# Both attentions' P x V products over four groups of 32 output rows in place of two

## The chip, the cores and the metric

The kernel runs on the eight cores of one Trainium2 chip. Each core computes 32 of the 256 output tokens and reads everything else that it needs, all weights included, from memory by itself; the cores exchange nothing. The time is the device time of the slowest core in microseconds (us). The profile was taken in one further execution; its rows are of core 0, the slowest one, unless a core is named.

## What is computed

One layer of an encoder with two attentions and a mixture of experts, for 272 tokens (16 of them learned "meta" tokens) of width 2048. The parts that matter here are the two products of attention weights with values and what follows them:

```python
a = p[:, 0] - lam * p[:, 1]                       # differential attention: 8 heads, two softmaxes each
o_da = jnp.einsum('bhqk,bkhe->bqhe', a, v)        # values of width 128 a head
o_da = rms_norm(o_da, da_out_norm_g) * (1.0 - lam_init)      # over the 128 of each head
y_da = o_da.reshape(B, L, 1024) @ w_branch_da
...
o_na = einsum('bhqj,bjhd->bqhd', p_win, v_nb) + einsum('bhqm,bmhd->bqhd', p_meta, vm)   # 16 heads of width 64
y_na = o_na.reshape(B, L, 1024) @ w_branch_na
mixed = sigmoid(gate_da) * y_da + sigmoid(gate_na) * y_na
h = h + mixed @ w_out
h = h + peer_ffn(rms_norm(h), w_query, sub_keys, expert_u, expert_v)
```

`peer_ffn` looks up 16 experts for each of 8 heads and each token, so it gathers 128 rows of 16 KB a token.

## The kernel before

**Weights.** All projections read 128 chunks of 1 MB (128 x 2048 float32) in one fixed order, `ORDER`, through a ring of 8 slots, `w_slot`. SyncE (SP) requests chunk n at line 302 as soon as `chunk_used` says that TensorE is done with chunk n-8. The order is: 24 chunks for k and q, 24 for `gate_da` and `v` in threes, then `gate_na` 0 and 1, then `kv_na` 0 to 15 with one `gate_na` chunk behind every second one up to `gate_na` 7, then `gate_na` 8 to 15, 16 branch chunks, 16 of the output projection and 16 of the experts' query. So `kv_na` 5 is chunk 57 counted from 0, `gate_na` 4 is 58, `kv_na` 6 is 59, and `branch_da` 7 is 87.

**How a chunk is used.** Chunks of `k`, `v` and `kv_na` are needed at more precision than one pass gives: ScalarE (ACT) rounds half a chunk to `w_hi` (line 426), VectorE (DVE) subtracts it from the chunk to `w_lo` (line 630), and TensorE (PE) makes three products into the accumulator `kv` (lines 952 and 957). There are three buffers for each. The other chunks are used by `grouped` (line 936): the stationary operand is 32 tokens wide, and the array's four groups of 32 columns, g = 0 to 3, take a quarter of the chunk each, so that the result stands in four groups of 32 rows in PSUM ("core row" = 32 g + token). A name such as `128*32` in a row means a stationary operand of 128 rows and 32 columns.

**P x V of the differential attention.** `values_da` stands in TensorE's order behind the products of `kv_na` 5. The transposed attention weights are `pt` (keys x head-in-group c x key tile n x 128 columns, which are 4 blocks j = 2 g + s of 32 tokens: head half g, softmax s). The values are `v_a`, `v_b`, `v_c` (key tiles of 128, 112 and 32 keys, by 1024). Each head's output of 32 x 128 is the sum of six products (two softmaxes by three key tiles). Before, heads 4 g + c go to output rows 32 g, for g = 0 and 1, at columns 128 c of the PSUM bank `mid`. All six products of a head follow each other, and all four heads of a group, so that 48 products in a row make two runs of 24 to the same group of rows. TensorE then goes on with `gate_na` 4 and `kv_na` 6.

**The norm behind it.** ACT squares `mid` (line 533), DVE sums (757), ACT makes the reciprocal root (406 and 408) and DVE scales (760 and 764) into `o_s`. In both engines' orders this stands between the splittings of `kv_na` 5 and those of `kv_na` 6: ACT cuts one half chunk between the square and the root. `pv_da_done`, `o_da_sq`, `o_da_var`, `o_da_rstd` and `o_da_out` are the semaphores. GpSimd (POOL) also waits for `pv_da_done` before it clears `z` (347) and writes the selection tables (355).

**P x V of the neighbourhood attention.** At `gate_na` 13 (line 1147), 16 products of 32 x 64 go to rows 64 to 127 of `mid`; DVE copies them to `o_s` (789). Then `o_s` is transposed (`turn_rows("O", o_s)`) to `o_t`, and the branch projections read `o_t` as stationary operand, 32 columns at a time.

**Experts.** GpSimd gathers 128 expert rows (2 MB) at a time into five slots (line 384); DVE takes dot products (914) and TensorE spreads tokens (1231) and sums (1241), 32 times. The first gather needs the routing, which starts when the eighth query chunk has been used.

## Time and profile before

| | |
|---|---|
| time, median of 3 runs | 644.52 us (644.22 to 646.31) |
| profiled execution, span of core 0 (first to last instruction) | 642.0 us |
| spans of the eight cores | 633.0 to 642.0 us |
| TensorE (PE) busy | 458.8 us, 71% |
| VectorE (DVE) busy | 218.5 us, 34% |
| ScalarE (ACT) busy | 125.5 us, 20% |
| DMA engines, mean over the span | 320 GB/s, 205.71 MB |

The span ends with the last instruction; the measured time of a run is some 2.5 us longer (644.5 against 642.0). Busy shares are averages over stages with different limits. So the profile is read by stretches: the table of 40 slices first, then windows of a few microseconds with the rate of the transfers beside the engines, then the chain of work that ended last, and the single instructions where two of these meet. "Granted clock" is TensorE's, as a share of 2.4 GHz.

### The profile page before, as it was taken

What the parts mean: (1) busy time and instruction counts of PE and PEld (TensorE: products, weight loads), DVE (VectorE), ACT (ScalarE), POOL (GpSimd) and SP (SyncE); (2) the same over time, 40 slices, a digit from 0 to 9 for tenths busy, and PEclk for the clock granted to TensorE, in tenths of its full rate; (3) what the DMA queues carried; (4) which work ended last, traced back from release to release, by engine and by line L of the source; (5) the groups of instructions that cost most, each with busy time, mean ns of one, the idle gap of its engine ahead of it and who ended that gap; (6) DMA issues with size and microseconds to landing.
All of it is one profiled execution on the core that took longest, in us unless ns stands there. A gap on an engine that the chain in (4) does not pass through costs nothing.

```text
span 642.0 us, 5903 instructions; the slowest of 8 cores (633.0 to 642.0 us)
## 1 busy us (share of the span) xinstructions
PE 458.8 (71%) x2418; PEld 210.4 (33%) x2418; DVE 218.5 (34%) x307; ACT 125.5 (20%) x220; POOL 57.6 (9%) x69
## 2 busy tenths in 40 slices
PE   2779984999999989765566655772866656565655
PEld 1446552665655556420010002221322212121211
DVE  4412222633349066540000001147442433334343
ACT  5312123232265065420000003001100000000000
POOL 1330000000000050000000003020111111111110
PEclk9889998889999988985656557555565655655656
DMA  8999999999999959999999999989999999999994
GB/s 241 309 319 339 325 332 337 340 336 328 341 326 329 332 197 300 333 338 335 331 333 335 336 339 336 336 278 303 335 329 342 336 332 324 343 337 338 329 341 166
DMA packets 26667, 205.71 MB, mean 320 GB/s; under 512 B 4240, under 2 KB 5136, under 8 KB 6032
## 3 DMA queue, kind: packets, MB, share of 16 engines
q1 hardware_dynamic: 21888, 138.23, 64.9%
q0 software_dynamic: 4752, 67.11, 31.4%
q8 instruction: 19, 0.31, 0.2%
q14 instruction: 8, 0.07, 0.0%
HBM read 205.06 MB, written 0.26 MB: 320 GB/s over the span
## 4 chain that ended last, share of the span: by engine, by line
DMA 48%; PE 34%; DVE 9%; SPq 4%; issue 2%; ACT 2%; POOL 0%; DVEq 0%; POOLq 0%; ACTq 0%
DMA w_slot<-in_weights 29%; DMA uv_slot<-in_experts,expert 19%; PE kv L952 11%; PE kv L957 6%; DVE junk L914 4%; PE side L936 3%; PE kv L1231 3%; PE mid L1084 2%; PE mid L1241 2%; PE mid L972 2%; SPq L308 2%; SPq L311 1%; DVE w_lo L630 1%; PE kv L936 1%; ACT w_hi L426 1%
## 5 line engine op out<-in xcount | busy, mean ns | idle before, releaser
L914 DVE CUSTOM_DVE_ANT_0 junk<-uv_slot,kv 128x2048 f32<-128x2048 f32 x32 | 73.2, 2287 | 116.0 <-DMA uv_slot<-in_experts,expert 104.2
L630 DVE TENSOR_TENSOR w_lo<-w_slot,w_hi 128x1024 fp32r<-128x1024 f32 x64 | 76.9, 1222 | 101.7 <-ACT w_hi L426 101.4
L952 PE MATMUL kv<-w_hi,tok_hi 128*128 128x512 f32 (+1 forms) x192 | 67.9, 437 | 30.3 <-ACT w_hi L426 23.3
L426 ACT ACTIVATE w_hi<-w_slot 128x1024 fp32r<-128x1024 f32 x64 | 66.3, 1054 | 107.4 <-DMA w_slot<-in_weights 90.5
L952 PE MATMUL kv<-w_hi,tok_lo 128*128 128x512 f32 (+1 forms) x192 | 64.5, 419 | 0.0
L1241 PE MATMUL mid<-uv_slot,z 128*32 128x512 f32 x256 | 61.5, 1055 | 1.3 <-ACT z L613 1.3
L957 PE MATMUL kv<-w_lo,tok_hi 128*128 128x512 f32 (+1 forms) x192 | 58.7, 416 | 3.0 <-DVE w_lo L630 2.9
L1231 PE MATMUL kv<-xp,sel_high 96*128 96x512 f32 x64 | 31.2, 634 | 39.2 <-DVE dot L914 39.2
L952 PEld LDWEIGHTS kv<-w_hi,tok_hi 128*128 128x128 f32 (+1 forms) x192 | 36.0, 198 | 58.8 <-issue 40.9
L1231 PE MATMUL kv<-xp,sel_low 96*128 96x512 f32 x64 | 32.3, 654 | 31.0 <-DVE dot L914 31.0
L384 POOL DMA_INDIRECT uv_slot<-in_experts,expert x31 | 29.4, 949 | 181.0 <-PE mid L1241 146.4
L936 PE MATMUL kv<-w_slot,m_t 128*32 128x512 f32 x128 | 29.8, 1032 | 17.8 <-DMA w_slot<-in_weights 17.1
L936 PE MATMUL kv<-w_slot,o_t 128*32 128x512 f32 x128 | 26.9, 936 | 20.9 <-DMA w_slot<-in_weights 20.3
L952 PEld LDWEIGHTS kv<-w_hi,tok_lo 128*128 128x128 f32 (+1 forms) x192 | 37.7, 196 | 11.4
L957 PEld LDWEIGHTS kv<-w_lo,tok_hi 128*128 128x128 f32 (+1 forms) x192 | 36.4, 192 | 15.2 <-DVE w_lo L630 4.8
L609 ACT ACTIVATE act_t<-dot 128x1 f32<-128x1 f32 x32 | 6.5, 203 | 174.4 <-DVE dot L914 174.4
L1231 PEld LDWEIGHTS kv<-xp,sel_high 96*128 96x128 f32 x64 | 17.3, 298 | 69.5 <-DVE dot L914 66.7
L1182 PE MATMUL kv<-w_slot,x_t 128*32 128x256 f32 x256 | 27.9, 586 | 14.5 <-DMA w_slot<-in_weights 14.4
L1231 PEld LDWEIGHTS kv<-xp,sel_low 96*128 96x128 f32 x64 | 18.1, 313 | 58.2 <-DVE dot L914 55.2
L936 PE MATMUL side<-w_slot,tok_f 128*32 128x512 f32 x256 | 34.5, 642 | 1.9 <-DMA w_slot<-in_weights 1.9
L365 POOL CAST xp<-x_cut 32x512 fp32r<-32x512 f32 x8 | 5.7, 716 | 155.3 <-ACT x_cut L576 154.7
L1182 PEld LDWEIGHTS kv<-w_slot,x_t 128*32 128x32 f32 x256 | 9.3, 152 | 29.5 <-DMA w_slot<-in_weights 21.9
(204 smaller groups left out, 288.0 us busy)
## 6 DMA issues: line engine op xcount, KB each, us to landing
w_slot<-in_weights SPq DMA_DIRECT2D x128, 1024.0 KB, 18.9
hid<-in_hid SPq DMA_DIRECT2D x4, 544.0 KB, 11.4
uv_slot<-in_experts,expert POOLq DMA_INDIRECT x31, 24.7
gain<-in_gain SPq DMA_DIRECT2D x1, 256.0 KB, 14.6
h_own<-in_h_own SPq DMA_DIRECT2D x1, 256.0 KB, 14.7
out_h<-out_sb SPq DMA_DIRECT2D x1, 256.0 KB, 2.0
rpb<-in_rpb SPq DMA_DIRECT2D x1, 224.0 KB, 14.8
alibi<-in_distance SPq DMA_DIRECT2D x1, 136.0 KB, 8.9
```

What stands on the lines that cost most here:

```text
L308: sp.dma_start(tile[:], a[name]).then_inc(const_in, 16)
L384: pool.indirect_dma_start(uv_of(i)[:], None, a["experts"], bass.IndirectOffsetOnAxis(ap=expert[:, wave, u:u + 1], axis=0)) \
L426: act.activation(w_hi[i % SPLITS][:], w_slot[n % RING][:, first:first + 1024], ACT.Copy).then_inc(ev["hi_ready"], 1)
L630: dve.tensor_tensor(w_lo[i % SPLITS][:], w_slot[n % RING][:, first:first + 1024], w_hi[i % SPLITS][:].bitcast(F32), ALU.subtract).then_inc ...
L914: dve.tensor_tensor_reduce(junk[:], uv_of(i)[:, 0:D], kv[:], 1.0, 0.0, ALU.mult, ALU.add, dot[:, i:i + 1]).then_inc(ev["dot_done"], 1)
L936: ins = pe.matmul(bank[g * OWN:(g + 1) * OWN, :], lhs, w[:, g * GC:(g + 1) * GC], start=first, stop=last, skip_group_check=True)
L952: pe.matmul(kv[0:size, base + 512 * h:base + 512 * (h + 1)], tok[:, k, first:first + size], hi[:, 512 * h:512 * (h + 1)], start=k == 0 and ...
L957: ins = pe.matmul(kv[0:size, base + 512 * h:base + 512 * (h + 1)], tok_hi[:, k, first:first + size], lo[:, 512 * h:512 * (h + 1)], start=F ...
L972: ins = pe.matmul(mid[g * OWN:(g + 1) * OWN, 0:256], tok_f[:, k, 1, :], w[:, 1024 * c + 256 * g:1024 * c + 256 * (g + 1)], start=k == 0, s ...
L1182: ins = pe.matmul(query[wave][g * OWN:(g + 1) * OWN, :], x2_t[:, k % 4, k // 4 * OWN:(k // 4 + 1) * OWN], w[:, 1024 * c + 256 * g:1024 * c ...
L1231: ins = pe.matmul(kv[:, g * GC:(g + 1) * GC], pair, xp[:, g * GC:(g + 1) * GC], start=True, stop=True)
L1241: ins = pe.matmul(mid[g * OWN:(g + 1) * OWN, :], z[:, i % Z_RING, OWN - 1 - u:2 * OWN - 1 - u], uv_of(i)[:, D + g * GC:D + (g + 1) * GC], ...
```

## The change

The output rows of both P x V products are laid out anew. `mid` now has the differential attention in columns 0 to 255 and the neighbourhood attention in columns 256 to 511, each over all 128 rows. Of the differential heads, group r of 32 rows holds heads 2 r and 2 r + 1 (b = 0, 1) at columns 128 b. The loops are turned inside out as well: for each b, for each of the six terms, the four groups r follow one another, so that four products in a row go to four groups. The number of products is the same (48 and 16), and so is each one's shape. The neighbourhood heads follow the same scheme (4 heads a group, columns 256 + 64 x (2 b + s)).

What reads the results follows: the square, the sum, the two scalings and the copy work on 128 x 256 where they worked on 64 x 512, and the branch projections take their 32 columns of `o_t` from other places in the same number of products. The order of the 1024 attention features, and so the weights, stay.

```diff
--- before.py
+++ after.py
@@ -228,7 +228,7 @@
         pt = place("pt", [P, 4, 3, P])
         at_o = cursor[0]
         o_s, o_sq = place("o_s", [P, GC]), place("o_sq", [P, GC], at=at_q + GC * 4)
-        o_var, o_ln, o_rstd = (place(n, [P, 4]) for n in ("o_var", "o_ln", "o_rstd"))
+        o_var, o_ln, o_rstd = (place(n, [P, 2]) for n in ("o_var", "o_ln", "o_rstd"))
         n_var, n_ln, n_rstd = (place(n, [P, 16]) for n in ("n_var", "n_ln", "n_rstd"))
         p_na = place("p_na", [P, 4, NA_KEYS])
         n_max, n_neg, n_sum, n_inv = (place(n, [P, 4]) for n in ("n_max", "n_neg", "n_sum", "n_inv"))
@@ -530,10 +530,10 @@
 
 
             act.wait_ge(ev["pv_da_done"], 1)
-            act.activation(o_sq[0:64, :], mid[0:64, :], ACT.Square).then_inc(ev["o_da_sq"], 1)
+            act.activation(o_sq[:, 0:256], mid[:, 0:256], ACT.Square).then_inc(ev["o_da_sq"], 1)
             cut_high(1)
             act.wait_ge(ev["o_da_var"], 1)
-            rsqrt(o_ln[0:64, :], o_rstd[0:64, :], o_var[0:64, :], P, ev["o_da_ln"], ev["o_da_rstd"])
+            rsqrt(o_ln[:], o_rstd[:], o_var[:], P, ev["o_da_ln"], ev["o_da_rstd"])
             cut_high(len(CUTS) - cuts[0])
 
 
@@ -754,14 +754,14 @@
 
 
             dve.wait_ge(ev["o_da_sq"], 1)
-            dve.tensor_reduce(o_var[0:64, :], o_sq[0:64, :].rearrange("p (h e) -> p h e", e=P), AX.X, ALU.add).then_inc(ev["o_da_var"], 1)
+            dve.tensor_reduce(o_var[:], o_sq[:, 0:256].rearrange("p (h e) -> p h e", e=P), AX.X, ALU.add).then_inc(ev["o_da_var"], 1)
             dve.wait_ge(ev["o_da_rstd"], 1)
-            by_head = o_s[0:64, :].rearrange("p (h e) -> p h e", e=P)
-            dve.tensor_tensor(by_head, mid[0:64, :].rearrange("p (h e) -> p h e", e=P),
-                              o_rstd[0:64, :].unsqueeze(2).broadcast_to([64, 4, P]), ALU.mult).then_inc(ev["o_da_scaled"], 1)
+            by_head = o_s[:, 0:256].rearrange("p (h e) -> p h e", e=P)
+            dve.tensor_tensor(by_head, mid[:, 0:256].rearrange("p (h e) -> p h e", e=P),
+                              o_rstd[:].unsqueeze(2).broadcast_to([P, 2, P]), ALU.mult).then_inc(ev["o_da_scaled"], 1)
             dve.wait_ge(ev["o_da_scaled"], 1)
             dve.wait_ge(ev["og_ready"], 1)
-            dve.tensor_tensor(by_head, by_head, o_gain[0:64, :].unsqueeze(1).broadcast_to([64, 4, P]), ALU.mult).then_inc(ev["o_da_out"], 1)
+            dve.tensor_tensor(by_head, by_head, o_gain[:].unsqueeze(1).broadcast_to([P, 2, P]), ALU.mult).then_inc(ev["o_da_out"], 1)
             cut_low(len(CUTS) - cuts[0])
 
 
@@ -786,7 +786,7 @@
             dve.wait_ge(ev["pn_inv"], 1)
             dve.tensor_tensor(p_na[:], p_na[:], n_inv[:].unsqueeze(2).broadcast_to([P, 4, NA_KEYS]), ALU.mult).then_inc(ev["pn_normed"], 1)
             dve.wait_ge(ev["pv_na_done"], 1)
-            dve.tensor_copy(o_s[64:P, :], mid[64:P, :]).then_inc(ev["o_na_out"], 1)
+            dve.tensor_copy(o_s[:, 256:512], mid[:, 256:512]).then_inc(ev["o_na_out"], 1)
             sigmoid(gate2, ev["gate2_exp"], ev["gate2_den"], ev["gate2_ready"])
 
 
@@ -1074,15 +1074,16 @@
 
             def values_da():
 
-                for g in range(2):
-                    for c in range(4):
-                        h = 4 * g + c
-                        terms = [(s, n, v, size) for s in range(2)
-                                 for n, (v, (_, size)) in enumerate(((v_a, TILE_A), (v_b, TILE_B), (v_c, TILE_C)))]
-                        for i, (s, n, v, size) in enumerate(terms):
+                values = [(s, n, v, size) for s in range(2)
+                          for n, (v, (_, size)) in enumerate(((v_a, TILE_A), (v_b, TILE_B), (v_c, TILE_C)))]
+                for b in range(2):
+                    for i, (s, n, v, size) in enumerate(values):
+                        for r in range(GROUPS):
+                            h = 2 * r + b
+                            g, c = h // 4, h % 4
                             j = 2 * g + s
-                            ins = pe.matmul(mid[g * OWN:(g + 1) * OWN, c * P:(c + 1) * P], pt[0:size, c, n, j * OWN:(j + 1) * OWN],
-                                            v[0:size, h * P:(h + 1) * P], start=i == 0, stop=i == len(terms) - 1,
+                            ins = pe.matmul(mid[r * OWN:(r + 1) * OWN, b * P:(b + 1) * P], pt[0:size, c, n, j * OWN:(j + 1) * OWN],
+                                            v[0:size, h * P:(h + 1) * P], start=i == 0, stop=i == len(values) - 1,
                                             skip_group_check=True)
                 ins.then_inc(ev["pv_da_done"], 1)
 
@@ -1140,11 +1141,13 @@
                     pe.wait_ge(free_of("PN"), TURN["PN"] // 2 + 1)
 
                     pe.wait_ge(ev["o_da_out"], 1)
-                    for c in range(4):
-                        for g in range(2):
-                            for s in range(2):
+                    for b in range(2):
+                        for s in range(2):
+                            for r in range(GROUPS):
+                                g, c = r // 2, 2 * (r % 2) + b
                                 j, h = 2 * g + s, 8 * g + 2 * c + s
-                                ins = pe.matmul(mid[(2 + g) * OWN:(3 + g) * OWN, (2 * c + s) * DH:(2 * c + s + 1) * DH],
+                                first = 2 * P + b * P + s * DH
+                                ins = pe.matmul(mid[r * OWN:(r + 1) * OWN, first:first + DH],
                                                 pt_na[0:NA_KEYS, c, j * OWN:(j + 1) * OWN], v_na[0:NA_KEYS, h * DH:(h + 1) * DH],
                                                 start=True, stop=True, skip_group_check=True)
                     ins.then_inc(ev["pv_na_done"], 1)
@@ -1155,10 +1158,10 @@
             pe.wait_ge(free_of("O"), TURN["O"] // 2 + 1)
 
             pe.wait_ge(ev["kv_na_out"], 2)
-            for name, bank, g0 in (("branch_da", y_da, 0), ("branch_na", y_na, 2)):
+            for name, bank, c0 in (("branch_da", y_da, 0), ("branch_na", y_na, 2)):
                 for k in range(KC // 2):
-                    g, c = g0 + k // 4, k % 4
-                    grouped(name, k, o_t[:, c, g * OWN:(g + 1) * OWN], bank, k == 0, k == KC // 2 - 1)
+                    r, c = k // 2, c0 + k % 2
+                    grouped(name, k, o_t[:, c, r * OWN:(r + 1) * OWN], bank, k == 0, k == KC // 2 - 1)
 
             pe.wait_ge(ev["m_ready"], 1)
             turn_rows("M", m_1)
```

TensorE's order around the differential product, the last of the 48 before, with `gate_na` 4 (slot 51) and the first products of `kv_na` 6 behind them:

```order
L1084 MATMUL mid<-v_a,pt 32x128
L1084 MATMUL mid<-v_b,pt 32x128
L1084 MATMUL mid<-v_c,pt 32x128
L936 MATMUL side<-w_slot_51,tok_f 32x512 x4
L952 MATMUL kv<-w_hi_59,tok_hi 112x512 x2
```

and the same place now:

```order
L1085 MATMUL mid<-v_a,pt 32x128 x4
L1085 MATMUL mid<-v_b,pt 32x128 x4
L1085 MATMUL mid<-v_c,pt 32x128 x4
L936 MATMUL side<-w_slot_51,tok_f 32x512 x4
L952 MATMUL kv<-w_hi_59,tok_hi 112x512 x2
```

Each row is now four products of one key tile, to four groups; there are 12 such rows (two b by two softmaxes by three tiles) where there were 48 of one product each. Nothing moves past them.

VectorE's order at the norm, where the splitting of `kv_na` 5 (slot 50) ends and that of `kv_na` 6 (slot 52) begins:

```order
 L630 TENSOR_TENSOR w_lo_61<-w_slot_50,w_hi_58 128x1024
-L757 TENSOR_REDUCE o_var<-o_sq 64x4
-L760 TENSOR_TENSOR o_s<-mid,o_rstd 64x512
-L764 TENSOR_TENSOR o_s<-o_s,o_gain 64x512
+L757 TENSOR_REDUCE o_var<-o_sq 128x2
+L760 TENSOR_TENSOR o_s<-mid,o_rstd 128x256
+L764 TENSOR_TENSOR o_s<-o_s,o_gain 128x256
 L630 TENSOR_TENSOR w_lo_62<-w_slot_52,w_hi_59 128x1024
```

No instruction moves; three change their shape, and each has 256 columns where it had 512. On ScalarE the same holds:

```order
-L533 ACTIVATE o_sq<-mid 64x512
-L426 ACTIVATE w_hi_59<-w_slot_52 128x1024
-L406 ACTIVATE o_ln<-o_var,eps 64x4
-L408 ACTIVATE o_rstd<-o_ln 64x4
+L533 ACTIVATE o_sq<-mid 128x256
+L426 ACTIVATE w_hi_59<-w_slot_52 128x1024
+L406 ACTIVATE o_ln<-o_var,eps 128x2
+L408 ACTIVATE o_rstd<-o_ln 128x2
```

The cut of `kv_na` 6 (`w_hi_59`) keeps its place between the square and the root. SyncE's and GpSimd's orders are the same as before.

## Rows read from the trace of the kernel before

**Rows 1.** The page: rate of the transfers in 40 slices of 16.05 us

```profile
GB/s 241 309 319 339 325 332 337 340 336 328 341 326 329 332 197 300 333 338 335 331 333 335 336 339 336 336 278 303 335 329 342 336 332 324 343 337 338 329 341 166
```

**Rows 2.** Windows of core 0: stretch, length, busy by engine, granted clock, DMA share, GB/s

```profile
190.00:211.00 21.00, 19.70 (x90) 12.01 (x89) 16.93 (x15) 11.77 (x16) 0.00 (x0) 1.00 1.00 333
...
205.00:220.00 15.00, 15.00 (x91) 9.28 (x88) 2.67 (x3) 2.12 (x2) 0.00 (x0) 1.00 0.99 338
220.00:225.00 5.00, 5.00 (x36) 2.66 (x33) 0.00 (x0) 0.00 (x0) 0.00 (x0) 1.00 0.85 295
225.00:230.00 5.00, 2.52 (x15) 1.04 (x14) 3.50 (x5) 3.82 (x6) 4.44 (x7) 0.98 0.63 229
230.00:235.00 5.00, 5.00 (x16) 3.62 (x16) 3.58 (x4) 2.23 (x3) 3.90 (x3) 0.68 0.19 48
...
220.00:255.00 35.00, 32.52 (x153) 19.79 (x151) 20.42 (x19) 17.61 (x19) 8.35 (x9) 0.89 0.77 250
...
300.00:400.00 100.00, 58.58 (x310) 10.60 (x314) 5.55 (x8) 6.03 (x12) 5.73 (x8) 0.57 1.00 334
```

**Rows 3.** The same window on the cores with the least and the most traffic

```profile
core 3: us, PE busy (x) PEld busy (x) DVE busy (x) ACT busy (x) POOL busy (x), PEclk, DMA share, GB/s
220.00:255.00 35.00, 32.52 (x151) 19.92 (x151) 20.74 (x19) 17.62 (x20) 8.32 (x9) 0.88 0.76 247
...
core 6: us, PE busy (x) PEld busy (x) DVE busy (x) ACT busy (x) POOL busy (x), PEclk, DMA share, GB/s
220.00:255.00 35.00, 32.53 (x159) 19.89 (x158) 21.60 (x19) 18.46 (x20) 10.34 (x9) 0.93 0.82 270
```

**Rows 4.** SyncE's requests of chunks, in order of time: start, length, what

```profile
210.96 0.33 SPq L302 DMA_DIRECT2D w_slot<-in_weights  x1
...
226.17 0.33 SPq L302 DMA_DIRECT2D w_slot<-in_weights  x1
...
233.43 0.33 SPq L302 DMA_DIRECT2D w_slot<-in_weights  x1
```

**Rows 5.** Chain of work that ended last, in order of time: start, length, what

```profile
210.93 14.20 PE mid L1084 x96
...
229.73 1.16 PE kv L957 x2
230.89 1.71 PE kv L952 x4
232.60 0.81 PE kv L957 x2
...
263.84 1.30 DVE v_na L769
...
283.49 21.20 DMA w_slot<-in_weights
...
430.08 1.98 PE kv L1182 x16
```

**Rows 6.** Instructions in order of time, with the idle time before one and who ended it

```profile
205.02 1.06 ACT L426 ACTIVATE w_hi<-w_slot 128x1024 fp32r<-128x1024 f32 x1 [1.06 <-DMA w_slot<-in_weights]
...
224.16 0.14 PEld L1084 LDWEIGHTS mid<-v_a,pt 128*32 128x32 f32 x2 [0.20 <-issue]
...
225.15 0.59 ACT L533 ACTIVATE o_sq<-mid 64x512 f32<-64x512 f32 x1 [17.21 <-PE mid L1084]
...
227.15 0.68 DVE L760 TENSOR_TENSOR o_s<-mid,o_rstd 64x512 f32<-64x512 f32 x1 [0.69 <-ACT o_rstd L408]
```

**Rows 7.** Chain again, the two smaller attention products of the neighbourhood: start, length, what

```profile
271.92 1.52 PE turn L1129 x32
...
280.53 1.04 PE mid L1147 x26
```

**Rows 8.** The windows' view of 271.7 to 273.2 us, where those scores run

```profile
271.70:273.20 1.50, 1.50 (x39) 1.50 (x35) 0.00 (x0) 0.00 (x0) 0.00 (x0) 0.50 1.02 360
```

**Rows 9.** Group by form, a 128 x 256 operation of VectorE: busy us, mean ns

```profile
L836 DVE TENSOR_TENSOR cand<-top 128x256 f32<-128x256 f32 x2 | 0.8, 406 | 0.0
```

**Rows 10.** In order of time: TensorE at the second branch chunk

```profile
285.45 0.30 PEld L936 LDWEIGHTS kv<-w_slot,o_t 128*32 128x32 f32 x8 [0.56 <-DMA w_slot<-in_weights]
```

## The prediction, made before the changed kernel was run

> **What bounds the kernel now.** I began with the 40 slices. The rate of the transfers lies between 326 and 341 GB/s from the third slice on almost everywhere, at the end of the weights as in the gathers, and the stretch of 300 to 400 us gives 334 GB/s at a DMA share of 1.00 with TensorE busy for 58.6 of 100 us [rows 1, 2]. So the transfers are the bound, and the engines matter only where they make the transfers pause. The slices show two such places: the one of 197 GB/s with its neighbour of 300, and 278 with 303 at the seam between weights and gathers [rows 1]. The first is the place of this change.
>
> The windows show the pause in detail. Up to 220 us the rate is 338; then it is 295, 229 and 48 GB/s in three stretches of 5 us. Over 220 to 255 us it is 250, against 334 in the undisturbed stretch [rows 2]. The lost bytes are worth 35 x (1 - 250/334) = **8.8 us**. On the other cores it is the same pause: with 336 for the usual rate, core 3 lost 35 x (1 - 247/336) = 9.3 us and core 6 35 x (1 - 270/336) = 6.9 us [rows 3].
>
> Its cause is in the requests. A chunk is asked for when TensorE has used the one eight before it. There is a request at 210.96, the next at 226.17, the one after at 233.43 [rows 4]. Between the first two lies the whole P x V block, 14.20 us from 210.93 [rows 5]. Before it, TensorE had been at the front of the arrivals: at 205.02 ACT had waited 1.06 us for a half of `kv_na` 5 to land [rows 6]. So the queue was nearly full at 211 us, and it ran dry about 12 us later. The chain of waits passes through TensorE, ACT and DVE up to 283.5 us and only then through transfers, but its first long wait there, 21.20 us from request to landing [rows 5], says that the queue held that much work when TensorE came. From about 240 us on it is the transfers that set the end, not the engines that the chain names there.
>
> A second account of the loss goes by landings. `kv_na` 5 lands at 205.02 [rows 6], and `branch_da` 7, thirty chunks later, at 283.49 + 21.20 = 304.69 [rows 5]; the last query chunk, forty further, lands at 430.08 [rows 5]. The forty take 125.39 us, 3.135 each. At that pace thirty take 94.0; they took 99.7. That is **5.7 us** lost. It is less than the bytes say, since a landing is that of a chunk's last piece: bytes of later chunks are already moved when a chunk counts as landed, and the pause lets the late pieces catch up. What the end of the kernel gains lies between the two.
>
> **The change part by part.** *The differential products.* 48 products take 14.20 us, 0.887 us for each triple of key tiles. The last matmuls of a triple and the next triple's loads are 0.20 us apart with nothing to wait for but issue [rows 6], at each step to or from the 32-key tile. Now four products of one tile go to four groups in a row. The nearest row with four groups is the neighbourhood's scores: 16 products of 112 columns took 1.52 us [rows 7], at half the clock [rows 8], so one round of four took 0.38 us. Scaled to 128 columns and the full clock that had held until 229.7 us this is 0.38 x 128/112 / 2 = 0.22 us a round, and 12 rounds take 2.6 us. That is the lower end. If each round costs what a single product did, so that the steps between tiles cost as much as now, the four triples of rounds take 4 x 0.887 = **3.6 us**. The upper end is the overlap of two groups only, as in the neighbourhood's P x V: 26 of 32 matmul records (13 of 16 products, of 64 columns) in 1.04 us [rows 7], 0.080 a product; doubled for 128 columns, 48 of them take 7.7 us. I take 3.6, since the shape and the steps between tiles are those of the block itself, and the four-group row shows that rounds of four keep the array streaming. The block ends 10.6 us earlier than now; 6.5 at the upper end, 11.6 at the lower.
>
> The row's 0.20 us gap stands at the step between key tiles of 112 or 128 rows and of 32 rows. The Trainium skill ("TensorEngine Tiling (Array Packing)", Key Properties) says that a change of tiling mode drains the engine. By that rule the gaps stay, but between rounds, 7 of them instead of 31, as the 3.6 assumes; without it the block would be 2.6.
>
> One rule speaks against the overlap. The scores' row took 1.52 us for 16 products with 32 loads, all of 128 rows [rows 7], which leaves no room for loads that wait. The Trainium skill ("TensorE: Matmul & The Clock Gate", Part 3: Packing small matmuls) says that a weight load overlaps matmuls in flight only where the row groups differ, and here they are the same. By the rule, with its figure of columns over 1.2 GHz a load, 96 loads would add 2.6 us, an estimate, and the block would take 6.2. I go by the row.
>
> *The norm behind it.* From the end of the block at 225.13 to the first `w_lo` product of `kv_na` 6 at 229.73 TensorE has 1 us of `gate_na` 4 and some of `w_hi` and else waits [rows 5]. In that time ACT squares (0.59 us), cuts a half chunk, takes the root, and DVE scales twice for 0.68 us each before it splits [rows 6]. On 128 x 256 a DVE operation takes 0.406 us [rows 9], so the two save 0.55 us together; the square saves up to 0.3. The sum is hidden behind ACT's cut. In all about 0.8 us earlier, and 0.5 if the square stays.
>
> *The requests.* The one of 226.17 moves to 226.2 - 10.6 = 215.6, and the one of 233.43 to 233.4 - 10.6 - 0.8 = 222.0. The queue that now runs dry about 12 us after the request of 210.96 gets two chunks in that time, 6.3 us of work, and then TensorE, which needs under 3 us for a `kv_na` chunk at full clock where one takes 3.135 to come, catches up. So **the pause goes**, even with the block at 7.7 us all but a part of it. This is why the block's 10.6 us does not come back whole: only the pause does, 5.7 us by landings and 8.8 by bytes. I take **7.0**, between the two. The late pieces that the pause let catch up have nearly two hundred microseconds to fall behind again, so part of the difference returns.
>
> *What is late next.* `kv_na` ends by landings instead of by TensorE: 263.84 [rows 5] becomes about 253. The neighbourhood attention behind it takes 283.5 - 263.8 = 19.7 us on ACT, DVE and TensorE, so it ends at about 273. The second branch chunk, for which TensorE waits at 285.45 [rows 10], would land at 278.5. So nothing new waits. The gathers follow in step: the first comes from the routing of the first query half, whose last chunk lands earlier by the same amount.
>
> *The neighbourhood products and the copy.* 16 products save at most 1.3 us in 280 to 282 and the copy 0.3. Transfers are full at that time, and TensorE waits for a chunk right after [rows 10], so this is worth nothing; if that cover were gone, 1.6. *GpSimd's* clearing and tables start 10.6 us earlier and are read only after the weights: nothing. The branch projections have as many products as before. SyncE's order is the same; each request behind 210.96 waits for less.
>
> The sum: span 642.0 - 7.0 = 635.0. The median of the runs is 2.5 us above the profiled span, so the time is 644.5 - 7.0 = **637.5 us**. The two accounts of the loss give 638.8 and 635.7.
>
> **The rivals.** *A part of the pause stays.* If rounds overlap only as two groups do (7.7 us), the requests come at 219.7 and 226.1. The second is as late as the first is now, with one chunk more in the queue, so the transfers are short for about 3 us, and a refill with one or two chunks at a time is slow, as now. That leaves 3 to 4.5 us of gain: 640 to 641.5. For it speaks that no row shows this shape in four groups; against it the scores' row.
>
> *No gain.* Either the products don't overlap at all, because the four groups hold operands of the same rows or write the same bank, and the block stays near 14.2. Or the lost bytes are no loss: cores share the memory, and after the pause a core might move faster to make up for it. Either gives 643 to 646. Against the first: the scores write one bank from four groups. Against the second: the rate after the pause is 334, no more than before it [rows 2].
>
> *Slower.* TensorE is now at the front of the arrivals from about 235 us on and waits a little at each chunk. If the granted clock then falls to half and stays there, as it is 0.57 on average at 300 to 400 us with TensorE busy 59% [rows 2], a half of `kv_na` takes up to 2.5 us (1.71 + 0.81 us [rows 5]), a chunk 5 where one comes in 3.1. Ten chunks and four `gate_na` chunks of 2 take about 60 us from 216, to 276 to 280, and the neighbourhood attention ends at about 297, 14 us later than now. The queue's 21 us would be used up before the branch chunks are asked for: another pause, of some 3 us above today's loss, 647.5 us. It decides once half clock holds for more than some two thirds of that stretch. Against it: from 190 to 211 us TensorE worked at the same front on the same chunks, with waits, and the clock was 1.00 [rows 2]; and the half clock at 229.7 was over by 233.4, with the engine fully busy. The Trainium skill ("TensorE: Matmul & The Clock Gate", HAM oscillation) describes a kernel that falls to half speed in each wait for a transfer; here the waits would be far shorter than in that stretch of 300 to 400.
>
> *More than the bytes.* All cores stop pausing at once, and the cores' spans come closer: below 635.5.
>
> **How the numbers follow.** The forecast (635.7 to 639.7) has 0.71; a part of the pause stays 0.13; no gain 0.09; slower 0.04; more than the bytes 0.03. The range takes the forecast and most of the second case: 635.6 to 641.2. A measurement of this kernel tells a change of 0.3%, 1.9 us, from none. Faster by more than that: 0.71 + 0.13 + 0.03 = 0.87; within it: 0.09; slower: 0.04.
>
> **What would show it.** Right: the P x V block takes 3 to 5 us; the requests behind 211 come at about 215.5 and 221 to 222; the window of 220 to 255 us shows over 325 GB/s in place of 250; `kv_na` ends near 253; the last query chunk is done near 423 to 425 instead of 432; the gathers take as long as before. Wrong: a block over 7 us (no overlap), a low rate in 220 to 240 with a short block (another cause of the pause), half clock through `kv_na` with requests that come late, or a new pause at 265 to 300 or at the seam to the gathers that gives the time back.

## The result and the profile after

The changed kernel takes **639.91 us** (median of 14 runs, 637.94 to 646.69), against 644.40 for 14 runs of the kernel before. The ratio is 0.9952, with a 95% interval of 0.993 to 0.9974: a gain of 3.1 us, between 1.7 and 4.5. The forecast had 7.0. In some executions the cores of one half of a chip were granted a lower clock (about 0.70 in place of 0.73) and took longer; the ratios, and the means over all executions below, leave these out (the medians of all 14 lie 4.5 us apart), and on the second chip below, where cores 4 to 7 ran so in nearly every execution, only cores 0 to 3 are compared. The profiled execution has a span of 638.1 us on its slowest core (before 642.0); the mean over the eight cores goes from 638.8 to 634.6, 4.2 less.

The page of the changed kernel: the span, and the rates in 40 slices of 16 us. The "seam" below is the place, at about 415 to 430 us, where the weights end and the gathers of expert rows begin.

```profile
span 638.1 us, 5903 instructions; the slowest of 8 cores (627.6 to 638.1 us)
...
GB/s 226 310 319 335 332 334 339 329 333 334 339 339 340 317 342 335 336 343 335 333 336 341 334 340 329 329 116 301 327 344 334 340 343 341 342 338 340 339 342 188
```

The slice of 197 GB/s in [rows 1] is now 342. But the seam slice, the 27th, has gone from 278 to 116. The rest of this document is about the half of the gain that is missing, and this line is where it first shows.

The first place first. The chain of waits, from the end of the differential attention:

```profile
211.60 3.75 PE mid L1085 x96
215.65 1.05 ACT w_hi L426
217.15 0.44 DVE o_s L760
217.61 0.42 DVE o_s L764
218.03 1.34 DVE w_lo L630
...
225.80 17.51 DMA w_slot<-in_weights
...
257.20 1.30 DVE v_na L769
...
273.05 24.03 DMA w_slot<-in_weights
297.12 1.98 PE kv L936 x8
```

Against [rows 5]: the P x V block takes 3.75 us in place of 14.20, the two scalings 0.44 and 0.42 in place of 0.68 each, and `kv_na` ends at 257.20 in place of 263.84. Its chunks now come from a wait for a landing (17.51 us from request to landing), not from TensorE. The block's own rows, in order of time (start, us, engine, line, operands), show one triple of rounds and the start of the next:

```profile
211.53 0.43 PE L1085 MATMUL mid<-v_a,pt 128*32 128x128 f32 x8
...
211.77 0.40 PE L1085 MATMUL mid<-v_b,pt 112*32 112x128 f32 x8
...
212.10 0.42 PE L1085 MATMUL mid<-v_c,pt 32*32 32x128 f32 x8
...
212.45 0.43 PE L1085 MATMUL mid<-v_a,pt 128*32 128x128 f32 x8
```

From 211.53 to 212.45 is 0.92 us for twelve products, where a triple of three had taken 0.887. The weight loads of the block show where the gaps are: one stands before each round on the 32-key tile and before the round behind it, seven in the whole block, 0.20 us each as before, and none stands between the tiles of 128 and 112 keys:

```profile
211.66 0.24 PEld L1085 LDWEIGHTS mid<-v_b,pt 112*32 112x32 f32 x8
212.10 0.15 PEld L1085 LDWEIGHTS mid<-v_c,pt 32*32 32x32 f32 x8 [0.20 <-issue]
```

The requests behind the one at 210.9, in order of time on SyncE:

```profile
216.36 0.33 SPq L302 DMA_DIRECT2D w_slot<-in_weights  x1
...
223.03 0.33 SPq L302 DMA_DIRECT2D w_slot<-in_weights  x1
```

They were at 226.17 and 233.43 [rows 4]. Windows of core 0 (start:end, length, busy time of PE, PEld, DVE, ACT and POOL, granted clock, DMA share, GB/s), which answer to [rows 2]; then those of the seam:

```profile
205.00:220.00 15.00, 13.04 (x142) 7.39 (x135) 7.96 (x9) 6.66 (x9) 4.16 (x8) 0.97 1.01 322
220.00:225.00 5.00, 5.00 (x18) 3.69 (x17) 3.37 (x3) 1.84 (x2) 2.23 (x2) 0.74 0.99 315
225.00:230.00 5.00, 5.00 (x26) 2.97 (x25) 3.96 (x4) 3.35 (x4) 0.00 (x0) 1.00 1.01 346
230.00:235.00 5.00, 4.02 (x22) 2.19 (x21) 1.42 (x2) 1.75 (x2) 0.00 (x0) 1.00 1.00 342
220.00:255.00 35.00, 31.31 (x132) 18.96 (x130) 21.12 (x19) 17.23 (x17) 2.23 (x2) 0.96 1.00 336
400.00:450.00 50.00, 28.06 (x208) 11.44 (x200) 22.40 (x87) 4.69 (x11) 5.00 (x5) 0.60 0.78 250
415.00:420.00 5.00, 3.51 (x36) 1.37 (x34) 3.59 (x21) 0.38 (x1) 0.00 (x0) 0.78 0.65 231
420.00:425.00 5.00, 3.45 (x32) 1.19 (x32) 4.46 (x15) 0.16 (x1) 0.00 (x0) 0.56 0.19 79
425.00:430.00 5.00, 4.12 (x40) 1.82 (x36) 1.23 (x6) 0.48 (x2) 2.33 (x3) 0.76 0.03 15
```

The kernel before, in the same windows of the seam:

```profile
415.00:420.00 5.00, 3.55 (x32) 0.99 (x24) 4.51 (x24) 0.17 (x1) 0.00 (x0) 0.50 0.99 336
420.00:425.00 5.00, 2.09 (x20) 0.75 (x24) 3.55 (x12) 0.22 (x1) 0.00 (x0) 0.50 1.00 341
425.00:430.00 5.00, 4.79 (x36) 2.04 (x32) 1.11 (x6) 0.00 (x0) 1.27 (x2) 0.50 0.56 208
400.00:450.00 50.00, 28.19 (x193) 12.00 (x186) 20.90 (x86) 4.65 (x11) 5.01 (x5) 0.50 0.95 308
```

The pause is gone: 336 GB/s over 220 to 255 us in place of 250. The bytes are then ahead, and they run out ahead of the routing: the first gather cannot be asked for before the eighth query chunk is complete and routed. The rows of these two events, of the kernel after:

```profile
406.29 1.94 PE L1185 MATMUL kv<-w_slot,x_t 128*32 128x256 f32 x16 [1.32 <-DMA w_slot<-in_weights]
...
427.06 1.25 POOL L384 DMA_INDIRECT uv_slot<-in_experts,expert  x1 [31.07 <-issue]
```

and of the kernel before:

```profile
405.60 1.93 PE L1182 MATMUL kv<-w_slot,x_t 128*32 128x256 f32 x16 [1.75 <-DMA w_slot<-in_weights]
...
428.43 1.25 POOL L384 DMA_INDIRECT uv_slot<-in_experts,expert  x1 [33.41 <-issue]
```

On core 0 the eighth query chunk is used at 406.29 in place of 405.60, although 35 x (336 - 250)/334 = 9.0 us worth of bytes had been regained by 255 us. On this core nothing of them is left there; the cores differ by some us in this, so I go by their mean.

**A table by landings.** The trace has 16 landings for each chunk. A core has 16 DMA engines, and while the queue is full some 16 packets are under way at a time, so I take a landing for that of the piece which one engine moved; the engine's number the trace doesn't tell. From the landings I worked out, for each kernel, the mean over its cores of: the length of the P x V block, the time from the last piece of chunk 57 (`kv_na` 5) to that of chunk 87 (`branch_da` 7), the first and the last piece of chunk 119 (the eighth query chunk), and the end. Three chips took part. From the second one only cores 0 to 3 stand in the table.

```
chip    kernel           block   57 to 87   119 first   119 last   end
first   before           14.2    99.6       401.6       405.6      638.8
first   after            3.75    95.4       391.5       402.5      634.6
second  before_again     14.2    99.6       397.2       400.5      631.3
second  before_third     14.2    101.7      398.3       402.9      634.0
second  after_oldorder   14.2    100.0      397.8       401.8      633.0
second  after_again      3.75    94.9       387.6       397.0      628.7
second  after_third      3.75    93.6       388.5       394.3      625.2
second  after_block2     7.9     94.2       391.6       395.8      627.2
second  after_cap5       3.75    94.8       387.6       396.3      627.2
second  after_drain      3.75    94.9       397.0       399.2      629.2
second  before_noseam    14.2    100.6      399.3       402.2      648.0
second  after_noseam     3.75    95.1       387.4       396.7      639.7
second  before_g0early   14.2    101.7      398.8       403.4      640.0
second  after_g0early    3.75    94.2       388.4       395.2      630.9
third   before_fourth    14.2    99.2       395.7       398.3      627.1
third   after_fourth     3.75    94.7       385.2       395.9      625.1
third   after_block3     14.5    98.6       395.2       398.4      627.2
third   after_na_old     3.75    93.9       385.8       395.0      624.0
```

Two things are to be seen on every chip. The first piece of chunk 119 lands about 10 us earlier, which is the gain that the bytes promise; the last piece lands 2.4 to 3.2 us earlier on the first and third chip, and 3.5 and 8.6 in the two pairs of the second. And in the means of each chip the end lies at nearly the same distance behind that last piece in every kernel whose gathers are untouched (233.2 and 232.1 us on the first, 228.8 to 229.2 on the third, 230.0 to 231.7 on the second), while its distance behind the first piece differs between the kernel before and the changed one by 6 to 9 us. So the end goes by the last piece, to 1 or 2 us. Two expectations below had named the last weight chunk (127) for this; behind that one the distance differs more between the kernels (204.1 and 206.1 us on the third chip), and chunk 119 is the one that the routing of the first gathers waits for.

**All executions of the second chip.** A row above is one execution, and executions scatter by some us. The spans of the cores are there for every execution, so these are the means of cores 0 to 3 over all of them, with the error of the mean; the kernels of one group ran beside each other:

```
group   kernel           executions   mean span, us
one     before           11           632.3 +- 0.4
one     after_oldorder    8           632.0 +- 0.4
one     after_drain       6           629.0 +- 0.5
one     before_noseam     7           647.5 +- 0.3
one     after_noseam      8           639.9 +- 0.2
two     before           10           633.3 +- 0.5
two     after_again       6           628.6 +- 0.5
two     after_block2      7           626.0 +- 0.6
two     after_cap5        7           627.7 +- 0.3
three   before           10           632.4 +- 0.3
three   after_third       6           627.1 +- 0.5
three   before_g0early    8           638.6 +- 0.4
three   after_g0early     6           632.2 +- 0.7
```

The gain of the change is 4.7 and 5.3 us here, where the two pairs of single executions in the first table gave 2.6 and 8.8.

### The profile page after: what moved, and what is told of

The parts are those of the page before. It is cut to its first block, busy times and chain, and to the rows that moved or that the text cites. A ratio compares the mean times of both kernels' runs of the same rounds, so it can differ in the third digit from the quotient of the medians.

```text
span 638.1 us, 5903 instructions; the slowest of 8 cores (627.6 to 638.1 us)
## 1 busy us (share of the span) xinstructions
PE 442.5 (69%) x2418; PEld 197.0 (31%) x2418; DVE 217.4 (34%) x307; ACT 124.5 (20%) x220; POOL 55.6 (9%) x69
## 4 chain that ended last, share of the span: by engine, by line
DMA 55%; PE 25%; issue 7%; DVE 5%; SPq 4%; ACT 2%; POOL 1%; DVEq 0%; POOLq 0%; ACTq 0%
DMA w_slot<-in_weights 31%; DMA uv_slot<-in_experts,expert 24%; PE kv L952 9%; PE kv L957 5%; DVE junk L914 3%; PE side L936 2%; PE kv L1234 2%; PE mid L1244 2%; SPq L308 2%; SPq L311 2%; PE mid L972 2%; PE kv L936 1%; ACT w_hi L426 1%; DVE w_lo L630 1%; POOL uv_slot L384 1%
## 5 line engine op out<-in xcount | busy, mean ns | idle before, releaser
L952 PE MATMUL kv<-w_hi,tok_hi 128*128 128x512 f32 (+1 forms) x192 | 66.0, 426 | 35.9 <-ACT w_hi L426 14.3
L1244 PE MATMUL mid<-uv_slot,z 128*32 128x512 f32 x256 | 59.6, 1023 | 1.3 <-ACT z L613 1.3
L952 PEld LDWEIGHTS kv<-w_hi,tok_hi 128*128 128x128 f32 (+1 forms) x192 | 34.2, 190 | 64.5 <-issue 46.3
L1234 PE MATMUL kv<-xp,sel_low 96*128 96x512 f32 x64 | 28.5, 587 | 36.1 <-DVE dot L914 36.1
L936 PE MATMUL kv<-w_slot,o_t 128*32 128x512 f32 x128 | 30.1, 1033 | 20.4 <-DMA w_slot<-in_weights 19.7
L1185 PE MATMUL kv<-w_slot,x_t 128*32 128x256 f32 x256 | 26.2, 557 | 12.8 <-DMA w_slot<-in_weights 12.7
L1234 PEld LDWEIGHTS kv<-xp,sel_low 96*128 96x128 f32 x64 | 15.9, 275 | 61.8 <-DVE dot L914 59.4
```

The source lines that it names most:

```text
L936: ins = pe.matmul(bank[g * OWN:(g + 1) * OWN, :], lhs, w[:, g * GC:(g + 1) * GC], start=first, stop=last, skip_group_check=True)
L952: pe.matmul(kv[0:size, base + 512 * h:base + 512 * (h + 1)], tok[:, k, first:first + size], hi[:, 512 * h:512 * (h + 1)], start=k == 0 and ...
L1185: ins = pe.matmul(query[wave][g * OWN:(g + 1) * OWN, :], x2_t[:, k % 4, k // 4 * OWN:(k // 4 + 1) * OWN], w[:, 1024 * c + 256 * g:1024 * c ...
L1234: ins = pe.matmul(kv[:, g * GC:(g + 1) * GC], pair, xp[:, g * GC:(g + 1) * GC], start=True, stop=True)
L1244: ins = pe.matmul(mid[g * OWN:(g + 1) * OWN, :], z[:, i % Z_RING, OWN - 1 - u:2 * OWN - 1 - u], uv_of(i)[:, D + g * GC:D + (g + 1) * GC], ...
```

## The experiments

The expectations weigh two theories. Theory L: the end goes by the last piece of each chunk, and what the leading DMA engines idle costs nothing. Theory S: the bytes count, and the wait for the routing at the seam takes back a part of those that were regained.

**The order alone.** The new layout, with the products in the old sequence, head after head:

```diff
-                for b in range(2):
-                    for i, (s, n, v, size) in enumerate(values):
-                        for r in range(GROUPS):
+                for r in range(GROUPS):
+                    for b in range(2):
+                        for i, (s, n, v, size) in enumerate(values):
```

> The changed kernel with the new layout of rows, but the differential products in the old order: all six products of a head behind each other, and both heads of a group, before the next group. It tells the layout from the order. Both theories: the block takes about 14.2 us again, the pause at 220 to 250 us is back (a rate near 250 GB/s in 220 to 255), and the time is that of the kernel before, within 1 us: 643 to 645. If it stays near 640, the gain came from the shorter norm operations and not from the products.

Measured: 646.96 us (643.78 to 650.83) beside 648.21 for the kernel before. The chain of waits of its slowest core, core 5, has the block at full length, and the window at 246 GB/s:

```profile
221.10 14.36 PE mid L1085 x96
```

```profile
220.00:255.00 35.00, 33.05 (x180) 19.05 (x179) 14.91 (x14) 12.10 (x14) 6.39 (x9) 0.93 0.74 246
```

On cores 0 to 3 the mean over all executions is 632.0 beside 632.3. The layout and the halved norm are worth nothing that can be seen here; the gain is that of products of four groups in turn.

**No seam.** In both kernels the first 16 gathers read a fixed list in place of the routing's, and may start once the eighth query chunk is used (the main lines of the edit):

```diff
-                if u == 0:
+                if u == 0 and wave:
                     pool.wait_ge(ev["idx_ready"], wave + 1)
                 if i == 0:
-                    pool.wait_ge(chunk_used, DONE["kv_na"])
+                    pool.wait_ge(chunk_used, QUERY_DONE[0])
```

> The changed kernel, with the first 16 gathers reading rows from a fixed random list instead of the routed ones (the answer for the first half of the experts is not the reference's), so that they wait for no routing: the first may be requested as soon as the eighth query chunk is used, the others as their slots come free. Theory L (the end goes by the last pieces: the DMA engines that lag never stopped at this seam for long, so what the leading ones idle there costs nothing): the idle stretch at 415 to 435 us goes, but the time falls by at most 3 us against the changed kernel, and the distance to the kernel before treated in the same way stays 3 to 5 us. Theory S (the seam takes the gain back: the 8 us of pause are saved and 4 us of them lost again in the wait for the routing): the time falls by 8 us against the changed kernel, to about 632, and the distance to the kernel before treated in the same way grows to about 8 us.

> The kernel before with the same fixed list for the first 16 gathers (again another answer for half of the experts). Theory L: it falls by at most 3 us, to 641 to 643, and stays 3 to 5 us behind the changed kernel treated so. Theory S: it falls by the 4 us that its own seam loses, to about 640, and is 8 us behind the changed kernel treated so.

Measured: 650.96 us for the changed kernel and 659.94 for the one before. Both are slower than with the seam, which neither theory had. The early gathers take their share of the transfers from the query chunks of the second half (the last one lands at 438.7 in place of 420.2 with the seam), only five gathers fit, and nothing is consumed until the second half is routed. The distance between the two kernels over all executions of cores 0 to 3 is 7.6 us, as against 4.7 and 5.3 in the plain pairs of that chip. Theory L had 3 to 5, theory S about 8. So some 2 to 3 us of the gain may well be held back at the seam in the plain kernels; but the early gathers change the end of the weights in both kernels, and the seam was not taken away but moved, so this is a hint and no more.

**Only the first gather early.** The same with one gather, asked for when twelve query chunks are used (again the main lines):

```diff
-                if u == 0:
+                if u == 0 and wave:
                     pool.wait_ge(ev["idx_ready"], wave + 1)
+                if i == 1:
+                    pool.wait_ge(ev["idx_ready"], 1)
                 if i == 0:
-                    pool.wait_ge(chunk_used, DONE["kv_na"])
+                    pool.wait_ge(chunk_used, QUERY_DONE[0] + 4)
```

> The changed kernel, in which the first gather alone reads rows of a fixed random list (so one sixteenth of the first half of the experts is not the reference's) and is asked for when query chunk 11 has been used, some 10 us before the routing is done; the second to the fifth wait for the routing as ever. Its 2 MB fill the idle stretch at the seam, which the earlier try with all sixteen early gathers could not, since its slots filled up and made a new pause. Theory L: the leading engines fill their idle time with it, the lagging ones had next to none, and the end moves by 0 to 2.5 us. Theory S: all 6 us of the traffic are saved, the end comes 4 to 6 us earlier than in the changed kernel.

> The kernel before with the same single early gather (again another answer for one sixteenth of the first half). Theory L: the end moves by 0 to 2.5 us as in the changed kernel, so the distance between the two stays what it is without the early gather. Theory S: its seam idles less, so it gains 2 to 4 us, 2 us less than the changed kernel gains.

> The changed kernel as it is once more, for a second comparison with the kernel before and as the partner of the run with the early gather. On cores that run undisturbed, the last weight chunk lands 4 to 5 us earlier than in the kernel before and so does the end; thirty chunks from kv_na 5 to branch_da 7 take 95 us where they take 99.5 before.

> The kernel before for a trace from the same chip. Thirty chunks from kv_na 5 to branch_da 7 take 99.5 us on undisturbed cores; from the landing of the last weight chunk to the end it is 207 to 210 us, as in the changed kernel, though the idle stretch at the seam is only half as long.

Measured: 642.19 and 653.34 us, beside 636.56 and 648.30 for the plain pair of the same group. Over all executions of cores 0 to 3 both kernels take 5 to 6 us longer (627.1 to 632.2, and 632.4 to 638.6), so the sizes that both theories expected were missed. The last query chunk is complete 10.9 us later than without the early gather (429.1 against 418.2 in the profiled execution of the changed kernel), and on core 0 three routed gathers went out at 416.3 to 418.8, ahead of the last query chunks too. So the seam was filled, with 341 GB/s over 400 to 445 us on core 0, and nothing was gained: the bytes went in at the expense of chunks that the second half's routing waits for. The distance between the two kernels is 6.4 us with the early gather and 5.3 without, no difference that these errors let one tell. The plain pair itself lay further apart in its profiled executions than expected: thirty chunks took 101.7 and 93.6 us in place of 99.5 and 95.

**Waiting for every piece.** Does the spread of the pieces itself cost time? Here SyncE lets all eight chunks land before it asks for chunk 100, which brings the 16 engines level at the price of a small pause:

```diff
+                if n == 100:
+                    for m in range(n - RING, n):
+                        sp.wait_ge(landed[m % RING], 16 * (m // RING + 1))
```

> The changed kernel, in which SyncE asks for chunk 100 (output projection 4) only when all chunks before it have landed in full, so that all DMA engines stand level once, long after the P x V block. It makes a pause of its own. Theory L: the lagging engines lose only the restart, some 2 to 3 us, although the mean rate loses 7 to 9 us; the spread between the first and the last piece of a chunk falls from 10 us to 1 and has grown to 2 or 3 us at the seam; the idle time at the seam shrinks; the time rises by 2 to 3 us to 642 to 643. Theory S agrees on the spread and the seam, but counts bytes: the drain costs 7 to 9 us and the seam gives back 4 to 5, so the time rises by 3 to 5 us.

Measured: 640.65 us (639.69 to 643.80). The first piece of chunk 119 comes at 397.0 in place of 387.6, the last at 399.2 in place of 397.0 (388.5 and 394.3 in the other execution of the changed kernel on that chip, where the pieces lay only 5.8 us apart); the end at 629.2 is 0.5 and 4.0 later than in these two. The page of its profile, that of core 6, shows the pause in the 22nd slice, and a seam of 299 and 299:

```profile
GB/s 232 314 327 334 335 336 344 338 327 311 279 311 299 334 344 342 345 336 327 335 342 220 332 341 344 345 299 299 346 333 342 333 344 338 341 339 340 349 341 184
```

About 9 us of the leading engines were thrown away at 340 us, and 2.2 us of them arrive at the last piece (4.9 against the other execution). So a pause costs the last piece a quarter to a half of what it costs the first. Over all executions the end is 0.4 and 1.9 us later than in the changed kernel of the other two groups, below the 2 to 3 us of theory L and well below the 3 to 5 of theory S.

**Less lead.** A chunk is asked for only when the one five before it has landed, so a leading engine can be at most five chunks ahead:

```diff
                     sp.wait_ge(chunk_used, n - RING + 1)
+                    sp.wait_ge(landed[(n - 5) % RING], 16 * ((n - 5) // RING + 1))
```

> The changed kernel, in which SyncE asks for a chunk only when the one five before it has landed in full, so that no DMA engine can lead another by more than some four chunks; where a chunk took 23 us from request to landing, it now takes 13 to 15. Theory L: the lead of the leading engines is worth nothing, a lagging engine still has three to four chunks (9 to 12 us) before it and never stops: the spread stays under 9 us, the idle stretch at the seam shrinks, and the time is that of the changed kernel within 1 us. Theory S: what the cap keeps the leading engines from moving is lost, and the time rises by 2 us or more. If it falls by more than 1 us, the leading engines' traffic holds up the lagging ones, and there is something to be had here.

> The changed kernel as it is, beside the others on one chip. Theory L (the end goes by the last piece of each chunk) and theory S (the wait at the seam takes bytes back) both give 639 to 641 with the kernel before at 644; L says that the time from the landing of the last weight chunk to the end is that of the kernel before, within 1 us, however large the idle stretch at the seam is.

> The kernel before as it is, for a trace from the same chip as the three others. Both theories: the pause at 220 to 250 us (about 250 GB/s over 220 to 255), a spread of the pieces of a chunk of 1 us behind the pause and 3 to 5 at the end of the weights, where it is 6 or more in the changed kernel. Theory L: the last weight chunk lands 3 to 5 us later than in the changed kernel, as much later as the end.

Measured: 639.50 us (636.47 to 641.33) beside 637.58 (636.88 to 640.81) for the changed kernel of the same group and 648.24 for the kernel before; on cores 0 to 3 the last piece of chunk 119 at 396.3 against 397.0, and 627.7 us over all executions against 628.6. No difference that can be told: the lead that the cap takes away was worth nothing, and the cap doesn't help the late pieces either. The spread at chunk 119 is 8.7 us in place of 9.4, and the idle stretch at the seam stays (283 GB/s over 400 to 445 us against 279), which theory L had not expected. The plain kernels' own times missed what was expected, as this chip is not the first one; and the distance from the last weight chunk to the end, expected equal within 1 us, is 206.7 us in the kernel before and 208.5 in the changed one.

**The block twice.** The products are made twice, so that TensorE is away for about the upper end of the forecast's bound with everything else as changed:

```diff
-                for b in range(2):
+                for b in (0, 1, 0, 1):
```

> The changed kernel with the differential products made twice over, so that the block takes twice 3.75, some 7.5 us, the upper end of the prediction. Both theories: the requests come at about 220 and 227 us, the queue has nearly 20 us of work at 211 and does not run dry, the window of 220 to 255 us stays over 325 GB/s, and the time is that of the changed kernel within 0.7 us. If it rises by 2 us or more, the pause begins with a shorter block than I think, and the gain depends on all of the block's 10 us.

Measured: 639.42 us (638.11 to 641.53), beside 637.58 for the changed kernel of the same group; the chain of its slowest core:

```profile
221.71 7.86 PE mid L1085 x192
```

Over 225 to 245 us the cores moved 291 GB/s where the changed kernel moved 337, so some 2.7 us of transfers were lost; the expected 325 was missed. On cores 0 to 3 (293 against 335 GB/s) the first piece of chunk 119 comes 4.0 us later than in the changed kernel of the same group, the last one 1.2 us earlier, and the mean span over all executions is no longer, 626.0 against 628.6. This is the clearest of all runs: **on these cores bytes were lost and nothing was paid for them.** On cores 4 to 7 it was not so: there the mean span is 2.3 us longer than in the changed kernel (635.2 against 632.9), and the 1.8 us by which the median rises come from them.

**The block three times**, on the third chip, with both kernels again beside it:

```diff
-                for b in range(2):
+                for b in (0, 1, 0, 1, 0, 1):
```

> The changed kernel with the differential products made three times over, 11.3 us in place of 3.75. Made twice (7.5 us) they cost 2 us of transferred bytes in 220 to 240 us and nothing at the end. Theory L (last pieces): the lagging engines keep work for about 12 us and then as long as it takes to land what is asked for late, so they lose about half of what they lose with 14.2 us: thirty chunks take 96 to 98 us, and the time rises by 1.5 to 3 us. Theory S (bytes): the window of 220 to 255 us falls to about 290 GB/s, 5 us of bytes, and the time rises by 4 to 5 us.

> The changed kernel as it is, the partner of the three others. On undisturbed cores thirty chunks from kv_na 5 to branch_da 7 take 94 to 95.5 us, and the end comes 4 to 6 us before that of the kernel before.

> The kernel before, for a trace from the same chip. Thirty chunks take 99.4 to 101.7 us on undisturbed cores, as in the three traces of it so far; from the last weight chunk's landing to the end it is as long as in the changed kernel, within 1.5 us.

Measured: the block was to take 11.3 us and took 13.8 to 15.2 on the eight cores, 14.5 in the mean, partly because TensorE stood still for 1.5 to 2.2 us in it. The chain of its core 0:

```profile
208.64 9.84 PE mid L1085 x254
218.47 2.19 issue
220.67 2.81 PE mid L1085 x34
```

So it became a run of the old length in the new form, and the 1.5 to 3 us that theory L had expected for 11.3 were not put to the test. Its ratio to the kernel before is 0.9995 (0.998 to 1.001), with 633.65 us; the changed kernel beside it has 0.9934 (0.9917 to 0.9952), with 629.02. **The gain hangs on the length of the block**: with the new layout, norm and neighbourhood attention kept and only the length given back, nothing is left of it that the runs can tell. The pages of the kernel before and of the changed one on this chip, in this order:

```profile
GB/s 230 314 326 341 336 342 344 339 343 326 336 348 345 343 165 288 340 349 342 348 339 338 342 347 343 342 296 305 347 343 344 340 342 342 350 340 342 349 345 184
```

```profile
GB/s 236 314 329 340 332 339 338 344 342 328 343 343 340 345 337 334 341 343 339 340 341 343 343 334 341 346 150 311 345 338 348 345 344 344 339 342 349 342 343 186
```

165 and 288 become 337 and 334, and 296 becomes 150. Over all eight cores the windows of 215 to 255 us go from 263 to 338 GB/s, 8.8 us of transfers at 343; those of 400 to 445 from 321 to 279, so that 5.5 us of these are given back. 3.3 are left. In these two plain kernels thirty chunks took 99.2 and 94.7 us, as expected; the end came 2.0 us earlier in the profiled execution and 4.9 by the medians, where 4 to 6 were expected. One core of each, core 1 of the kernel before and then core 0 of the changed one:

```profile
215.00:255.00 40.00, 37.28 (x181) 23.01 (x181) 22.65 (x20) 19.42 (x21) 8.16 (x9) 0.91 0.76 242
```

```profile
215.00:255.00 40.00, 35.11 (x160) 21.31 (x160) 26.31 (x22) 20.06 (x21) 2.38 (x2) 0.96 1.00 340
400.00:445.00 45.00, 24.45 (x164) 11.40 (x160) 23.21 (x88) 4.72 (x12) 5.94 (x6) 0.61 0.84 282
```

**The neighbourhood's half undone.** Its products go group after group again:

```diff
-                    for b in range(2):
-                        for s in range(2):
-                            for r in range(GROUPS):
+                    for r in range(GROUPS):
+                        for b in range(2):
+                            for s in range(2):
```

> The changed kernel with the neighbourhood's 16 products group after group (four for one group of rows, then the next) instead of in turn over the groups. The layout stays. Both theories: the products take 1.5 to 2 us in place of 0.5, at a time when the queue is full, and the time stays within 0.5 us. If it rises by more, the neighbourhood's part of the change was worth something after all.

Measured: 629.74 us (627.80 to 631.53), ratio 0.9944 (0.9924 to 0.9964), the same within the intervals as the changed kernel with 0.9934. The products there take 1.4 us of TensorE's busy time, against 0.6 in the changed kernel. Groups of instructions of the one and of the other, shapes apart:

```profile
L1150 PE MATMUL mid<-v_na,pt_na 112*32 112x64 f32 x32 | 1.4, 221 | 0.0
```

```profile
L1150 PE MATMUL mid<-v_na,pt_na 112*32 112x64 f32 x32 | 0.6, 219 | 0.0
```

By the time of its slowest core, no version was faster than the changed kernel by more than the runs can tell.

## Why the prediction was right in its direction and wrong in its size

- **The block, "14.20 to 3.6 us": right, 3.75.** The choice of the row of the block itself over the scores' row (2.6) was the good one: the gaps at the 32-key tile stayed, 0.20 us each, and there were 7 of them, as the 3.6 assumed. On the first of the two rules of the Trainium skill ("TensorEngine Tiling (Array Packing)", Key Properties: a change of tiling mode drains) the trace agrees: each of the seven gaps stands where the rows go from 112 to 32 or back to 128, and none where they go from 128 to 112. On the second ("TensorE: Matmul & The Clock Gate", Part 3: Packing small matmuls: loads overlap matmuls only where row groups differ) it doesn't: by that the block would have taken 6.2 us, an estimate, and 96 loads of 0.106 us and 96 matmuls of 0.28 us, all on the same rows within a key tile, went through in 3.75.
- **The norm, "in all about 0.8 us": right.** The square takes 0.38 us, the scalings 0.44 and 0.42.
- **The requests, "215.6" and "222.0": right**, 216.4 and 223.0. The block had begun 0.7 us later in this execution.
- **"The pause goes": right.** 336 GB/s where over 325 was set as the sign. `kv_na` ended at 257.2, not near 253: it ends by landings, and these came in later than I had them.
- **"What is late next: nothing new waits": right until 400 us.** The second branch chunk was used at 297.1, and TensorE waited there for landings as before. The neighbourhood's products and the copy were worth nothing, as said.
- **The rivals.** Not *no gain*: the four groups did overlap. Not *a part of the pause stays*, which with 640 to 641.5 would have given nearly the measured time for a wrong reason. That 639.91 still lies in the range of 635.6 to 641.2 is luck: it lies above the forecast's own 639.7, in the stretch that was added for this rival. Not *slower*: the granted clock over 220 to 255 us was 0.96. Not *more than the bytes*.
- **The step that failed: "I take 7.0, between the two … part of the difference returns"**, with "the gathers follow in step". The term is mis-sized: 3.1 us in the result (1.7 to 4.5), 4.2 on the third chip (0.9934 of 633.9). The sign set for it missed too: the last query chunk was to be done at 423 to 425 on core 0, and its matmuls began at 428.44 in place of 430.08:

```profile
428.44 1.07 PE L1185 MATMUL kv<-w_slot,x_t 128*32 128x256 f32 x16 [0.36 <-DMA w_slot<-in_weights]
```

The gathers did follow in step with the first query half, but on core 0 the first one was asked for only 1.4 us earlier (427.06 against 428.43), and the sign of a new pause at the seam, which the prediction had listed as one of being wrong, came true in part.

What the runs put in its place. The pause stopped all 16 DMA engines until the slowest had caught up. Before it the first and the last piece of a chunk lay 5.0 us apart, right behind it 1.1 and at chunk 119 4.0. Without it they drift on: 6.0 at chunk 55, 7.8 at 75 and 10.9 at 119. So of the 8 to 9 us that the bytes show, more than half was time in which the leading engines had nothing to do and the lagging ones still worked. Given back, it makes the leading engines earlier, by 10 us at chunk 119. But the routing waits for sixteen pieces, and the last came 3.15 us earlier (first chip) or 2.4 (third). The leading engines then stand idle at the seam, for want of a gather to move: the 231, 79 and 15 GB/s, at DMA shares of 0.65, 0.19 and 0.03, which are about ten, three and half an engine of sixteen. That is where the rest was returned: 5.5 of 8.8 us on the third chip.

The account by landings was thus the right one, since it counts last pieces, and I should not have gone up from it towards the bytes. Its 5.7 was still too much. It took the pace behind the pause, 3.135 us a chunk, which is the pace of freshly levelled engines; the stretch without a pause took 95.4 and 94.7 us for thirty chunks, not 94.0, so it is 4.2 and 4.5 us shorter. Chunk 57 itself came 0.8 and 0.6 us later in these executions, and from chunk 87 to 119 the drift took another 0.3 us on the first chip and 1.4 on the third, which leaves the 3.15 and 2.4. The reason that I gave for going up, that the late pieces "have nearly two hundred microseconds to fall behind again, so part of the difference returns", does not hold either: in the kernel before, the spread had only come back to 4.0 us by chunk 119, against 10.9 without the pause, so most of what the pause had levelled was still level when the routing needed the chunk, and the change gave it up.

**What stays open.** Why some DMA engines lag wasn't tried. The gain's size scatters in single executions: on cores 0 to 3 of the second chip two pairs gave 2.6 and 8.8 us at the end, with 3.5 and 8.6 at chunk 119; in the second pair the changed kernel's pieces lay only 5.8 us apart there, and why is not known. Over all executions it is 4.7 and 5.3. How much the idle time at the seam itself costs, beside the late pieces, is open between nothing and the 2 to 3 us of the runs without seam. On cores 4 to 7 of the second chip the same change gained 10.5 and 11.3 us, which was not followed up. Blocks between 7.9 and 14 us, where the loss sets in, were not measured, as the one made for it came out at 14.5.

## What to carry to other kernels

A pause in the transfers is to be priced by the last piece of the next chunk that something waits for, at the pace of a stretch without a pause and as a mean over the cores, not by the bytes that were not moved. Then look for the next place where the transfers themselves must wait for a result (here the routing): bytes that are early there idle, and what idles is subtracted from the gain. A queue of eight chunks here hid a TensorE absence of 7.9 us from the last pieces of cores 0 to 3 and one of 14.2 not, so shortening such an absence further than the queue hides is worth nothing; and 32-column products that go to the four groups in turn cost here about a quarter of what they cost one after the other (3.75 against 14.20 us).

## What the runs showed of the hardware that I had not expected

- The 16 DMA engines of a core drift apart while they are all kept full: the spread of one chunk's pieces grows from 6.0 us at chunk 55 to 10.9 at chunk 119, about 0.08 us a chunk (5.4 to 10.8 on the third chip, 3.1 to 5.8 in one execution of the second), and the pause before levelled it to 1.1 us at chunk 66.
- Gathers ahead of the last query chunks delay these: with one gather asked for early, the last chunk was complete 10.9 us later and the whole took 5 to 6 us longer.
- A row of 288 product records in the same form stood still after the 254th on every core, for 1.5 to 2.2 us, with nothing to wait for but issue, and on four of the cores for 0.1 to 0.4 us after the 126th too; of the rows of 192, that of core 2 stood still for 0.96 us after the 126th, and those of cores 0 and 3 had no such gap. The two places lie 128 records apart, each with its weight load; what TensorE waited for there the trace doesn't tell.
- The same two kernels ran at 644.4 and 639.9, 648.2 and 637.6, and 633.9 and 629.0 us on three chips: only kernels that ran beside each other can be compared.
